# A hybrid decoder layer on eight cores: the last group's splits ahead of the last chunk's, two filler products, and the mixer's totals, spreads, residual copies and latent moved by one place each

**Profile.** The page is one execution under the profiler, slowest core; times in us unless marked ns, Lnnn a source line. Parts: engine busy times, 40 slices in busy tenths (PEclk is TensorE's granted clock), DMA queues, the critical chain, the costliest instruction groups (busy, mean ns, idle before and its releaser), DMA issues.

```text
span 932.7 us, 10692 instructions; the slowest of 8 cores (926.2 to 932.7 us)
## 1 busy us (share of the span) xinstructions
PE 898.2 (96%) x3964; PEld 720.5 (77%) x3964; DVE 691.0 (74%) x960; ACT 372.7 (40%) x592; POOL 157.4 (17%) x114
## 2 busy tenths in 40 slices
PE   4899999999999999999999999999999989999995
PEld 1587888888888888888888888888887775678884
DVE  4799935778776786775867868678677877379975
ACT  4424034251432423314334142241445445378873
POOL 0000056221211222112121121212216200000000
PEclk9999999999999999999999999999999999999998
DMA  8885611130341422404234033241332529449991
GB/s 258 260 259 159 136 46 46 45 101 36 114 136 66 160 69 92 157 25 175 72 113 159 23 138 110 91 161 43 113 112 93 179 86 304 152 135 330 330 328 50
DMA packets 34168, 127.32 MB, mean 137 GB/s; under 512 B 4114, under 2 KB 4290, under 8 KB 33604
## 3 DMA queue, kind: packets, MB, share of 16 engines
q1 hardware_dynamic: 33524, 123.48, 40.2%
q0 software_dynamic: 592, 3.16, 1.7%
HBM read 126.09 MB, written 2.11 MB: 137 GB/s over the span
## 4 chain that ended last, share of the span: by engine, by line
PE 82%; DVE 6%; DMA 5%; ACT 2%; issue 2%; POOL 2%; SPq 1%; DVEq 0%; ACTq 0%; POOLq 0%
PE ps L775 23%; PE ps L777 23%; PE ps L776 23%; PE ps L1229 4%; PE ps L1246 2%; DMA raw_h<-wstream_in 2%; POOL acc L701 2%; DMA x<-xT_in 1%; PE ps L1159 1%; PE ps L782 1%; DVE w_lo L2252 1%; PE ps L1088 1%; PE ps L1091 1%; DMA late_raw<-w_modT_in 1%; PE ps L815 1%
## 5 line engine op out<-in xcount | busy, mean ns | idle before, releaser
L1976 DVE SCALAR_TENSOR_TENSOR x<-ps,gate_v,x 128x512 f32<-128x512 f32 x176 | 129.1, 747 | 41.8 <-PE ps L777 40.9
L1345 ACT ACTIVATE op_hi<-s_sums 128x512 fp32r<-128x512 f32 x72 | 44.5, 629 | 202.4 <-PE ps L777 91.4
L775 PE MATMUL ps<-u_lo,op_hi 128*128 128x512 f32 x288 | 113.2, 393 | 0.0
L777 PE MATMUL ps<-u_hi,op_hi 128*128 128x512 f32 x288 | 112.8, 392 | 0.0
L776 PE MATMUL ps<-u_hi,op_lo 128*128 128x512 f32 x288 | 112.6, 391 | 0.0
L775 PE MATMUL ps<-h_lo,op_hi 128*128 128x512 f32 x288 | 112.1, 389 | 0.4 <-DVE op_lo L1838 0.4
L777 PE MATMUL ps<-h_hi,op_hi 128*128 128x512 f32 x288 | 112.0, 389 | 0.0
L776 PE MATMUL ps<-h_hi,op_lo 128*128 128x512 f32 x288 | 112.0, 389 | 0.0
L1838 DVE TENSOR_TENSOR op_lo<-s_sums,op_hi 128x512 fp32r<-128x512 f32 x72 | 58.6, 825 | 48.3 <-ACT op_hi L1345 48.3
L1838 DVE TENSOR_TENSOR op_lo<-w_raw,op_hi 128x512 fp32r<-128x512 f32 x90 | 72.6, 809 | 18.9 <-ACT op_hi L1345 17.7
L775 PE MATMUL ps<-t_lo,op_hi 128*128 128x512 f32 x216 | 84.1, 389 | 0.0
(11 more groups left out here) (270 smaller groups left out, 1795.7 us busy)
## 6 DMA issues: line engine op xcount, KB each, us to landing
w_raw<-wstream_in SPq DMA_DIRECT2D x89, 512.0 KB, 5.4
late_raw<-w_modT_in SPq DMA_DIRECT2D x48, 512.0 KB, 3.4
raw_h<-wstream_in SPq DMA_DIRECT2D x45, 512.0 KB, 15.6
mod_raw<-w_modT_in SPq DMA_DIRECT2D x24, 512.0 KB, 6.2
x<-xT_in SPq DMA_DIRECT2D x8, 512.0 KB, 9.5
raw_x<-wstream_in SPq DMA_DIRECT2D x8, 512.0 KB, 16.0
wo_hi<-wo_in SPq DMA_DIRECT2D x1, 3072.0 KB, 13.8
line_dram<-one_line_dram POOLq DMA_DIRECT2D x1, 1536.0 KB, 15.2
```

The costliest lines, as they stand in the source:

```text
L775: pe.matmul(psum, wh, al, start=start, stop=False, **group)
L777: return pe.matmul(psum, wh, ah, start=False, stop=stop, **group)
L1345: act.activation(op_hi[:, m % RING, :], op_source(i, m), ACT.Copy).then_inc(hi_split, 1)
L1976: dve.scalar_tensor_tensor(out=x[:, d, half(h)], in0=ps[:, y_bank(i, n), :], scalar=gate_v[:, 0, d:d + 1], in1=x[:, d, half(h)], op0=ALU.m ...
```

**Starting point.**

| | us |
|---|---|
| median of 3 runs | 932.14 |
| lowest and highest | 929.9 and 933.13 |
| the profiled execution | 934.46 |
| its span, slowest core (core 2) | 932.7 |
| TensorE busy in it | 898.2 |
| VectorE busy | 691.0 |
| ScalarE busy | 372.7 |
| GpSimd busy | 157.4 |

**Reference program.**

```python
def swiglu(h, w_gate, w_up, w_down):
    return (jax.nn.silu(h @ w_gate) * (h @ w_up)) @ w_down

def reference(x, c, w_mod, b_mod, norm_ffn1, ...):
    c_act = jax.nn.silu(c)
    for l in range(DEPTH):                               # DEPTH = 1
        mod = c_act @ w_mod[l] + b_mod[l]
        sh1, sc1, g1, sh2, sc2, g2, sh3, sc3, g3 = jnp.split(mod, N_MOD, axis=-1)

        h = modulate(rms_norm(x, norm_ffn1[l]), sh1, sc1)
        x = x + FFN_RES_WEIGHT * g1[:, None, :] * swiglu(h, ffn1_gate[l], ffn1_up[l], ffn1_down[l])

        h = modulate(rms_norm(x, norm_mix[l]), sh2, sc2)
        x = x + g2[:, None, :] * token_mixing(h, w_in[l], q_norm[l], kv_norm[l], w_uq[l], w_ukv[l],
                                              sinks[l], w_o[l], rel_bias)

        h = modulate(rms_norm(x, norm_ffn2[l]), sh3, sc3)
        x = x + FFN_RES_WEIGHT * g3[:, None, :] * swiglu(h, ffn2_gate[l], ffn2_up[l], ffn2_down[l])
    return rms_norm(x, norm_final)
```

**Change tried.**

1. `ffn_step`: total(0) stands behind down row KC + 4 and no longer behind KC + 3. spread(2) keeps its place.
2. `projections`: spread(3) stands behind own row 5, not 6; ScalarE's deviation for it behind tile 4, not 5; VectorE's invert ahead of tile 6, not 7.
3. The two copies to x_tok stand in ScalarE's second half of the norm, behind tiles 6 and 7, and no longer behind the last key tile's copy and square.
4. spread(LAT_STD_AT + 1) stands ahead of turn_latent(0), and on VectorE latent(1) ahead of maxima(0).
5. lo2_part(2) stands behind the two halves of the residual.
6. In the second FFN the last group's inner_hi and inner_lo stand ahead of the split of the very last chunk, and TensorE has two fillers ahead of the last group's down products.

```diff
+WARM_NORM, WARM_LAST = 2, 2
...
-                    if last and n == KC + 3:
+                    if last and n == KC + 4:
                         total(0)
...
-                    if k == 6:
+                    if k == 5:
                         spread(3)
...
+                for _ in range(WARM_LAST):
+                    pe.matmul(ps[:, 0, 0:3 * P], ones, consts[:].rearrange("p c j -> p (c j)"), start=True, stop=True)
                 down2(NG - 1)
...
             absorbed_queries()
+            spread(LAT_STD_AT + 1)
             turn_latent(0)
             scores(1)
-            spread(LAT_STD_AT + 1)
             turn_latent(1)
...
-                    if c == 5:
+                    if c == 4:
                         deviation(STD_AT[s] + 1, D, (sum_used, 2))
...
+                    if c >= 6:
+                        j = c - 6
+                        act.wait_ge(x_turned, j + 1)
+                        act.activation(x_tok[:, half(j)], ps[:, 5 + j, :], ACT.Copy).then_inc(x_tok_done, 1)
...
-                    for n in chunks2("down", c - 1) if c >= 1 else ():
+                    rows = chunks2("down", c - 1) if c >= 1 else []
+                    for n in rows:
+                        if c == NG - 1 and n + SPLIT == N_SECOND - 1:
+                            inner_hi(c)
                         hi2_part(n + SPLIT)
-                inner_hi(NG - 1)
...
-                    if c == 7:
+                    if c == 6:
                         invert(STD_AT[1] + 1)
...
+                latent(1)
                 maxima(0)
-                latent(1)
...
```

More of the change, by code:

```diff
@@ L126 @@
 LATE_PER_STEP = 6
-WARM_NORM = 2
+WARM_NORM, WARM_LAST = 2, 2
 WARM_TOTAL, WARM_SPREAD = 2, 2
@@ L1581, in queries_and_keys @@
                 empty_latent(1)
-                for j in range(2):
-                    act.wait_ge(x_turned, j + 1)
-                    act.activation(x_tok[:, half(j)], ps[:, 5 + j, :], ACT.Copy).then_inc(x_tok_done, 1)
                 act.wait_ge(q_nT_done, 2)
@@ L2241, in attention @@
                 lo2_part(1)
-                lo2_part(2)
             def lo2_part(n):
@@ L2260, in residual @@
                     dve.tensor_tensor(to[:, half(h)], to[:, half(h)], source[:, half(h)], ALU.add).then_inc(done, 1)
+                lo2_part(2)
             def token_sums(j, ready, signal):
@@ L2332, in second_ffn @@
                         lo2_part(n + SPLIT)
-                    for n in chunks2("down", c - 1) if c >= 1 else ():
+                    rows = chunks2("down", c - 1) if c >= 1 else []
+                    for n in rows:
+                        if c == NG - 1 and n + SPLIT == N_SECOND - 1:
+                            inner_lo(c)
                         lo2_part(n + SPLIT)
-                inner_lo(NG - 1)
             def output():
```

**After the run.** The kernel now needs 0.57% less time.

| | before | after |
|---|---|---|
| median of 6 runs, us | 932.79 | 926.97 |
| profiled execution | 934.46 | 927.45 |
| its slowest core | 932.7 (core 2) | 925.7 (core 7) |

The ratio of the two is 0.9943, with a 95% interval of 0.9927 to 0.9959. That is 5.3 us faster, 3.8 to 6.8. The ratio leaves out one run of each kernel in which a whole die ran at a low clock (1030.87 and 1044.25 us); the medians in the table hold it. I call this chip A; the experiments ran on three others.

What follows compares the result with a forecast made beforehand. TensorE, busy for most of the span, was taken as the bound, with time won only at its waits or low clock. Core 5's 930.1 less 2.2 and 0.4, plus 1.8, gave 929.3; forecast 929.0 us, own range 927.8 to 930.4.

Steps and rivals of the forecast that it cites:

- Totals and spreads: Mixer norm: spread(2) 2.05 us earlier where the clock fell, 0.95 on core 5; spread(3) moved ahead gives 0.85 us.
- Residual copies: x_tok copies moved into ScalarE's idle stretches: the latent queries lose their wait and start 1.28 us earlier.
- Latent: Latent ahead of the attention's first maxima: normalise ends late, 0.85 us lost, waits of 0.9 and 1.1 us appear.
- Third low part: Low part behind the residual, in front of VectorE's squares' total: 0.0 us, between -0.1 and +0.2.
- The end: Last down products: uT_lo 1.14 us earlier, fillers eat most; gain 4.0 on core 2, 0.4 on core 5, nothing on core 7.
- The sum on core 5: Whole span of core 5: 930.1 less 2.2 in the mixer and 0.4 at the end, 927.5 us, then the slowest.
- The step that failed: Opening reading of the cores: core 5's 930.1 plus 1.8 gives 931.9, about the runs' median of 932.14.
- the slowest core gains in full: Rival over the whole span: most runs' slowest core resembles core 2, late loads stretching its last wait; 927 us, chance 0.18.
- the clock falls in a new place: Rival behind total(0) or before the first turn: eight or nine products 0.2 us longer, 1.8 us lost, 930.8; chance 0.15.

Runs made afterwards that it cites:

- edit 6 alone: Kernel before plus only the last group's splits ahead of the last chunk's and two fillers; chip B: ratio 1.0006, median core 936.15 to 936.25 us.
- edit 1 alone: Kernel before plus only total(0) moved behind down row KC + 4; chip B: ratio 0.9982, median core 936.15 to 933.8 us.
- without edit 4 and fillers: Changed kernel with spread(LAT_STD_AT + 1) and latent(1) in their old places, no last fillers; chip C undisturbed core 921.9 us (changed 923.7), chip D ratio 0.9964.

**Why the forecast was 2 us too high.**

- **Totals and spreads.** Right: 2.0 (1.0 where the clock had not fallen) for 2.05 and 0.95; 0.83 for 0.85.
- **Residual copies.** Right in the mechanism, 0.3 too small: 1.58 for 1.28. I took the bracket for the whole gap. At the end of the program I had counted the 0.16 us between issue and drawn end, here not.
- **Latent.** Right as a loss, 1.03 for 0.85, with the two waits at 0.58 and 0.85 for 0.9 and 1.1.
- **Third low part.** Right at 0: its 1.22 us fill the old wait of 0.79, and the norm's work follows at once. The stretches of chip C, with and without it, agree within 0.1 us.
- **The end.** Right that the fillers eat most of the exchange: the stretch to the end fell by 0.05 to 0.75 us on seven cores, for 0 to 0.4. The fillers took 1.14 us from their start to the first product, not the 1.28 that I had put in. Core 2 gained 5.1 for 4.0: I had left it 0.8 us idle behind the fillers, and in this execution no core had a wait there. As the last loads differ from one execution to the next, that is in part chance.
- **The sum on core 5.** 2.6 forecast, 2.6 measured (213.16 us from total(0) to the end of the last product, and 210.54 after). That it fits so well is in part luck: the copies gave 0.3 more and the latent took 0.2 more, and the two nearly cancel.
- **The step that failed** is the first one: "So the median is set by a core like core 5, and core 2 has something of its own". Core 5 is the odd one. Of the eight it alone had no fall at total(0), so it had the least to gain, and it alone reached total(0) at 709.65, where the latest of the kernel after was at 708.47. Taken as the rule for the maximum, it gave 927.5 for a slowest core that is 925.7: 1.2 of the difference is its late total(0), 0.6 lies behind it (core 7 needs 217.2 from total(0) to its last instruction, core 5 was to need 217.85; nearly all of it is the output behind the last product, 6.7 us on core 7 and 7.3 on core 5 before).

What the runs showed in its place goes the way of the rival "the slowest core gains in full" (927, chance 0.18), and only a part of it is shown. Core 5 gained least of the eight, 2.6, where their median gained 3.8 over the two stretches. Before, three things varied from core to core: when total(0) is reached, which the change leaves alone; a fall at total(0) on 22 of 32 cores, worth 1.0; and a last wait of 1.1 to 3.1 us on cores undisturbed to the end, sometimes with a fall behind it. The maximum over eight cores collects them, and the change takes the second away and leaves 0 to 0.5 us of the third.

Of chip A's 5.8 us between the medians, 3.8 are thus the typical core's shorter path. The other 2.0 are open. Only one execution of the kernel before has its cores listed there, and its core 2 alone can't speak for the rest. On chip C the slowest undisturbed core gained 4.55 against 4.05, on chip B edit 6 alone gave the slowest core nothing, and edit 1 alone gave it 1.7 us, where the rival asked for 5, 2 and 2.

The rival that the clock falls in a new place did not come. Behind the waits of 0.68 and 0.80 that follow total(0) and the three before the first turn, the granted clock was 1.00 on all eight cores of the profile after (708 to 726 us and 760 to 780). The rule of the Trainium skill that I had weighed for it ("TensorE: Matmul & The Clock Gate", Part 1: how busy the array has been recently sets the clock) would have made the parted waits add up to 930.8 us; the rows behind total(0) show that here they did not.

**What to carry to other kernels.**

When the time is a maximum over cores, work out the path's length on every core, and ask which delays strike some of them by chance: removing such a delay can give the maximum more than one core's sum says. A bracketed wait begins at the drawn end of a pipelined product, so add the difference between that and its issue slot. And a queue's wait that is moved ahead of a long list has to be paid by everything behind it: try the exchange and the fillers apart before keeping both.

**What was not expected of the hardware.**

The kernel before took 932.7 us on chip A and 942.8 and 945.9 on B and D, and the difference that the traces show is the granted clock. Stretches without edit 4 and fillers on chip C, core 2 and then core 0:

```profile
840.00:850.00 10.00, 10.00 (x42) 8.35 (x41) 9.27 (x9) 6.85 (x7) 0.00 (x0) 0.81 1.01 326
...
840.00:850.00 10.00, 10.00 (x48) 8.27 (x47) 10.00 (x11) 8.29 (x10) 0.00 (x0) 1.00 0.98 326
```

The same work, the same loads, at 0.81 on cores 2 and 3 and at 1.00 on cores 0 and 1 of the same die. Such stretches came in pairs of cores, up to some 165 us long (cores 6 and 7 on chip C, from about 150 to 315 us). The Trainium skill ("TensorE: Matmul & The Clock Gate", Part 1) tells of a limit of 13/16 that takes a whole die once three of its cores run dense products. The value agrees. That it takes a whole die does not: on chip A the kernel after ran all eight cores at 1.00 from 830 to 910 us, and chip C held one pair of a die at 0.81 beside another at 1.00. The measurement decides, and what picks the pair is open.
